# Second attention: ScalarE forms the exponentials three units ahead of its copies, not two

### What is the reference?

```python
def attend(blk):                      # a block of 128 queries
    qn, qr = blk
    s = (jnp.einsum('bqhd,bkhd->bhqk', qn, k_nope)
         + jnp.einsum('bqhr,bkr->bhqk', qr, k_rot)).astype(jnp.float32) * scale
    p = jax.nn.softmax(s, axis=-1)
    return jnp.einsum('bhqk,bkhd->bqhd', p.astype(v.dtype), v)
```

### Which lines change?

ScalarE's loop now begins with three exponentials and forms exp(u + 3) ahead of copy(u), where it formed two and then exp(u + 2) ahead of copy(u).

```diff
             for r in range(3):
                 eng.wait_ge(*at("pe_mod", 15))
                 copy(modrow[:, r, :], bank(5 + r)).then_inc(*inc("modrow", r))
-            b_exp(0)
-            b_exp(1)
+            for u in range(3):
+                b_exp(u)
             for u in range(32):
                 g, j = divmod(u, 4)
-                if u < 30:
-                    b_exp(u + 2)
+                if u < 29:
+                    b_exp(u + 3)
                 if j == 0 and g >= 2:
                     eng.wait_ge(*at("pe_Bo", g - 2))
                 eng.wait_ge(*at("pe_Bt", u))
```

### Where does the old version spend its time?

How to read it: one execution, slowest core, us unless ns; L and a number is a source line. 1 busy time by engine, 2 the same in 40 slices (tenths; PEclk the granted TensorE clock), 3 DMA queues, 4 the chain that set the end, 5 groups by cost and what they waited for, 6 DMA issues and landing times.

```text
span 1480.7 us, 17200 instructions
## 1 busy us (share of the span) xinstructions
PE 1423.7 (96%) x7028; PEld 936.6 (63%) x7028; DVE 597.2 (40%) x1101; ACT 461.9 (31%) x854; POOL 96.7 (7%) x101
## 2 busy tenths in 40 slices
PE   8989999999999999999997999999899999999997
PEld 6855476554433433433423789997777888888886
DVE  5367775443122222221123562216854433344424
ACT  6355386331101101101003432445624323223321
POOL 2000000100000000000001300014001111001100
PEclk9999989989999999999999999999999999999999
DMA  7489241258999999999998042212231313323301
GB/s 238 49 344 415 87 168 53 105 188 350 421 422 420 421 421 421 421 420 421 421 421 323 1 128 69 75 35 80 100 114 57 114 57 114 114 63 108 114 29 57
DMA packets 82992, 310.24 MB, mean 210 GB/s; under 512 B 7189, under 2 KB 43822, under 8 KB 56163
## 3 DMA queue, kind: packets, MB, share of 16 engines
q1 hardware_dynamic: 80912, 305.34, 52.5%
q10 hardware_dynamic: 1202, 2.15, 1.3%
q0 software_dynamic: 800, 1.66, 0.4%
HBM read 303.35 MB, written 5.78 MB: 209 GB/s over the span
## 4 chain that ended last, share of the span: by engine, by line
PE 81%; DMA 11%; DVE 4%; ACT 2%; issue 1%; POOL 0%; SPq 0%; ACTq 0%; POOLq 0%; DVEq 0%
PE ps L843 15%; PE ps L453 14%; PE ps L454 14%; PE ps L455 14%; DMA sb<-in_w_gate 6%; PE ps L697 4%; DMA sb<-in_w_up 4%; DMA sb<-in_w_down 2%; PE ps L794 1%; PE ps L549 1%; PE ps L831 1%; PE ps L730 1%; PE ps L593 1%; PE ps L658 1%; PE ps L599 1%; PE ps L681 1%
## 5 line engine op out<-in xcount | busy, mean ns | idle before, releaser
L843 PE MATMUL ps<-sb 128*64 128x512 f32 x1536 | 351.5, 599 | 13.4 <-DMA sb<-in_w_gate 4.8
L843 PEld LDWEIGHTS ps<-sb 128*64 128x64 f32 x1536 | 103.2, 136 | 218.6 <-issue 181.3
L1185 ACT ACTIVATE sb<-ps 128x512 f32<-128x512 f32 (+4 forms) x142 | 71.5, 527 | 220.0 <-PE ps L819 73.1
L454 PE MATMUL ps<-r_fl,r_top 128*128 128x512 f32 x344 | 135.2, 393 | 0.0
L455 PE MATMUL ps<-r_act,r_low 128*128 128x512 f32 x344 | 134.8, 392 | 0.0
L453 PE MATMUL ps<-r_act,r_top 128*128 128x512 f32 x344 | 134.4, 391 | 0.0
L2399 DVE TENSOR_TENSOR r_low<-raw,r_top 128x2048 fp32r<-128x2048 f32 x33 | 74.2, 2289 | 78.7 <-ACT r_top L1185 78.7
L2097 DVE TENSOR_TENSOR sb<-sb,ps 128x512 f32<-128x512 f32 x64 | 43.7, 687 | 141.4 <-PE ps L832 141.4
L453 PE MATMUL ps<-r_low,r_h 128*128 128x256 f32 x320 | 91.2, 285 | 0.0
L454 PE MATMUL ps<-r_low,r_h 128*128 128x256 f32 x320 | 90.6, 283 | 0.0
L1185 ACT ACTIVATE r_top<-raw 128x2048 fp32r<-128x2048 f32 x33 | 61.3, 1907 | 69.7 <-PE ps L455 69.7
(11 more groups left out here) (420 smaller groups left out, 2328.4 us busy)
## 6 DMA issues: line engine op xcount, KB each, us to landing
sb<-in_w_up SPq DMA_DIRECT2D x64, 1024.0 KB, 26.1
sb<-in_w_gate SPq DMA_DIRECT2D x64, 1024.0 KB, 26.2
sb<-in_w_down SPq DMA_DIRECT2D x64, 1024.0 KB, 26.4
sb<-in_w_mod SPq DMA_DIRECT2D x16, 1536.0 KB, 12.2
raw<-in_f_w_up SPq DMA_DIRECT2D x22, 1024.0 KB, 7.0
raw<-in_a_w_in SPq DMA_DIRECT2D x12, 1024.0 KB, 6.0
raw<-in_f_w_down SPq DMA_DIRECT2D x5, 2048.0 KB, 7.8
raw<-in_w_in SPq DMA_DIRECT2D x3, 1440.0 KB, 17.8
```

The costliest lines, as they stand in the source:

```text
L454: pe.matmul(o, a_hi, b_lo, start=False, stop=False)
L843: mm = pe.matmul(PS[64 * hf:64 * hf + 64, b * HALF:(b + 1) * HALF], lhsT(k), ring[c % RINGN][:, kk, hf * HALF:(hf + 1) * HALF], start=(k = ...
L1185: return act_(o, i_, ACT.Identity, bias=bias, scale=scale)
```

### What were the times without the change?

| what | value |
|---|---|
| median of 3 runs | 1480.23 us (1479.5 to 1481.26) |
| profiled execution | 1482.49 us, of which the trace spans 1480.7 us |
| PE busy | 1423.7 us (96%) |
| DVE busy | 597.2 us (40%) |
| ACT busy | 461.9 us (31%) |
| second attention, from its first scores to the last values | 185.45 to 252.63 us |

### What happened to the run time?

The kernel needs nearly the same time, 0.24% more.

| | before | changed | ratio, 95% interval |
|---|---|---|---|
| median, us (14 runs each, same chip) | 1480.26 (1478.65 to 1482.17) | 1483.74 (1481.41 to 1485.81) | 1.0024 [1.0016, 1.0032] |
| profiled execution, us | 1482.49 | 1481.41 | |
| its span, us | 1480.7 | 1479.6 | |

The change costs 3.5 us, with an interval from 2.4 to 4.7 (0.0016 and 0.0032 of 1480.26). That is slower. The 3.0 us that the prediction drew as its line lie inside the interval, so whether the loss is more than that isn't settled. The time lies inside the range and 0.7 us above the forecast of 1483.0.

The account below looks back on a forecast made before the run. The prediction took TensorE to bound the second attention, with ScalarE close behind and delays passing on in full. Losses of 0.85 + 1.26 + 0.67 = 2.78 us on 1480.23 gave 1483.0 us, range 1481.0 to 1485.0.

Parts of the forecast that it names:

- the line of 3.0: Whole time: 0.2% (3.0 us) stands for what a measurement can tell from no change; upward 1483.2 us.
- the eight places: Second attention: TensorE waits at heads(3), turns 5, 8, 13, 16, 21, 24 and turn(29); 2.78 us in all.
- Early 0.85: Start of the attention: exp(4) ahead of copy(1) delays q(2), rest(2) and so heads(3), once; loss 0.85 us.
- end 0.67: End of the attention: exp(29) ahead of copy(26) delays copy(27), for which turn(29) waits, once; loss 0.67 us.
- Middle 1.26: Units 2 to 25: one pattern three times, turns waiting for copies 0.22 and 0.20 us, 0.42 each time; loss 1.26 us.
- the 1.6 us allowed for longer hand-offs: High bound: two hand-offs 0.1 us longer at each of eight waits, 8 × 0.2 = 1.6 us, hence 1484.6 us.
- The exponentials win: Rival: sooner exponential ends turn(29)'s 0.54 us wait and copies are never late; 1479.7 us; chance 0.06.
- ScalarE the bound: Rival: hand-offs 0.1 us longer, eight waits grow 0.2 us each, new ones join, turn(28) first; 1484.6 us or more; chance 0.08.
- Absorbed: Rival: the expert stream begins by something other than TensorE's progress, so the time stays 1480.2 us; chance 0.04.
- The clock falls at turn(29): Rival: TensorE's longer stop around turn(29) drops its clock, costing 4.7 us on top of 2.78; 1487.7 us; chance 0.02.

Follow-up runs that it names:

- the run without the maximum: Changed kernel, but exponentials from unit 3 on take unit 2's maxima as offset and don't wait for their own; 57.78 us attention, 1480.61 us, ratio 1.0001 to before.
- the middle only: Kernel before, with three exponentials ahead only for copies 2 to 25, two elsewhere; 1484.57 us, ratio 1.0027, and again 1483.44 us, 1.0016.
- the end only: Kernel before, with two exponentials ahead until copy 25 and three for the last six copies; 1481.23 us, ratio 1.0004 to before.

### Why was the prediction right?

**The bound and the direction: right.** TensorE's own way through the attention bounds the stage, and each delay passes on to the experts in full: 3.52 us in the attention, 99.06 and 99.07 us behind it, 3.5 us in the medians. The odds leaned slightly the other way: no change that can be told had 0.52, slower 0.46, because the sum of 2.78 us lay below the line of 3.0.

**The mechanism: right, and shown.** The chain max(u + 3), exp(u + 3), copy(u), turn(u + 2) holds TensorE at the eight places that were named and nowhere else by more than 0.04 us. Without the link to the maximum 3.39 of 3.52 us go away.

**Early 0.85 and end 0.67: right within 0.02 and 0.07.** Done alone they measured 0.87 and 0.74. That turn(29) has exactly 0.67 in the table is luck: its chain from max(29) grew by 0.71 us (3.20 to 3.91), and 0.04 of these had already been lost at turn(28), which the prediction put at nothing; the instruction behind turn(29) adds 0.03.

**Middle 1.26: too small.** It measured 1.93 in the table (0.23 + 0.49 + 0.22 + 0.21 + 0.24 + 0.21 + 0.33) and 1.94 alone. Five of the six waits are the 0.20 to 0.22 of the prediction within 0.02. Two things were left out. A turn that has waited takes 0.65 to 0.66 us and not 0.60, and the instruction behind it loses 0.05 to 0.06, which makes 0.33 over six of them; the prediction took the whole price of a wait as the time by which the turn starts later. And turn(8) lost 0.29 more than turns 16 and 24, because exp(7) started late (the last section says more).

**The bounds: right in size, for another reason.** The measured time lies 0.7 us above the sum, within the 1.6 us allowed for longer hand-offs, but the hand-offs were not 0.1 us longer. That this allowance covered the miss was luck. Maximum to exponential measured 0.78, as taken, and copy to turn 0.64 in the middle and 0.68 at the end against 0.66; it was the turns behind the waits that were longer.

**The signs in the profile.** Heads(3), the waits that move from copies to exponentials, and turn(29)'s wait of over 1 us (1.14) came as written. The absolute ones did not: the output product starts at 251.66 and not some 2.8 us later than before, and the span is 1479.6, since that execution was ahead at its first scores and its clock rose sooner. By the prediction's own words an attention that ends ahead of 252.6 would have proved it wrong; that test was badly chosen, and the interval from turn(1) is the one to use.

**The rivals.** The exponentials win: fell; their wait at turn(29) ended, worth 0.54 us, but the wait for the copy took its place and more. ScalarE the bound: fell; the run without the maximum has the same list on ScalarE and loses 0.13 us. Turn(28), which that rival named as first to join, did join, with 0.04 us. Absorbed: fell, by the 99.07 us behind the attention. The clock falls at turn(29): fell; 1.00 in 240 to 250. With four ahead, where TensorE stands still far longer, the clock did fall inside the attention (0.93 from 200 to 250 us), so what this rival feared does happen in this stage, but in neither execution of the changed kernel. A second fall behind the attention does exist, but the changed kernel's two executions don't have it.

### What carries over to other kernels?

Forming a producer's work further ahead on an in-order engine moves its wait to the front of whatever is queued behind it; ask whose input the moved instruction waits for, and whether that input is computed just ahead of the consumer of what stands behind. There is a best distance with a steep flank on the far side (here 7.48, 0, 3.52 and 24.2 us for one to four ahead, the last with up to 3.5 us of a fallen clock). Where the clock's rise differs between executions, compare an interval that lies behind the rise, not the times since the span's start.

### What did the runs show of the hardware?

- **A wait costs more than its length.** The turns that waited for their bank last 0.65 to 0.66 us, those that didn't 0.60, and the next instruction starts 0.05 to 0.06 us later on top of the wait.
- **A pause without a reason in the trace.** Exp(7) starts at 197.50, though max(7) had started at 196.44 (with 0.78 to an exponential: 197.22) and copy(3) at 196.71 (with 0.48: 197.19). The trace puts the 0.20 us down to scores(8)'s last product, for which exp(7) has no need. It appears in all executions of the changed kernel and of the middle only, and not at exp(15) and exp(23), which stand in the same pattern. Its cause is open.
- **The clock's rises and falls are part of a run's scatter.** At the start of the attention the granted clock from 190 to 200 us was 0.76 before, 1.00 and 0.82 in two executions of the changed kernel, and 0.75 with the end only, whose early order is that of before. Ahead of the experts a second fall cost 1.8 us in some executions of some kernels.
